# Five-buffer expert combination, gates and rotary half turn by transfers, and an earlier variance in a two-layer hybrid trunk

**Trace summary.** The page is one execution under the profiler, slowest core; times in us unless marked ns, Lnnn a source line. Parts: engine busy times, 40 slices in busy tenths (PEclk is TensorE's granted clock), DMA queues, the critical chain, the costliest instruction groups (busy, mean ns, idle before and its releaser), DMA issues.

```text
span 1640.8 us, 16698 instructions
## 1 busy us (share of the span) xinstructions
PE 1288.5 (79%) x6586; PEld 747.2 (46%) x6586; DVE 535.1 (33%) x1092; ACT 390.4 (24%) x753; POOL 277.0 (17%) x279
## 2 busy tenths in 40 slices
PE   3899997977996788988771799797799577777770
PEld 1456473454344444555440466544545444444430
DVE  3227446354114232121003276455512510000005
ACT  4310125301223122222113311441023211111113
POOL 4210110002000123232222016000000022222222
PEclk9799999978997799999995799899899589999995
DMA  9637310253654499999986021011000469999974
GB/s 351 239 132 268 119 55 26 72 172 107 218 179 183 150 418 417 385 417 380 408 365 230 0 77 33 23 52 58 32 14 26 179 260 417 409 409 403 395 281 193
DMA packets 71728, 350.88 MB, mean 214 GB/s; under 512 B 12957, under 2 KB 21787, under 8 KB 36712
## 3 DMA queue, kind: packets, MB, share of 16 engines
q1 hardware_dynamic: 56220, 316.78, 49.8%
q0 software_dynamic: 12704, 22.03, 3.7%
q10 hardware_dynamic: 2732, 11.08, 1.7%
HBM read 334.36 MB, written 31.20 MB: 223 GB/s over the span
## 4 chain that ended last, share of the span: by engine, by line
PE 55%; DMA 23%; DVE 11%; ACT 6%; issue 3%; SPq 1%; ACTq 0%; POOL 0%; POOLq 0%; DVEq 0%
DMA ring<-in_exp_up 20%; PE ps L1297 10%; PE ps L1244 9%; PE ps L1084 4%; PE ps L990 4%; PE ps L851 3%; PE ps L1041 3%; PE ps L1312 2%; PE ps L1011 2%; PE ps L1193 2%; DMA ring<-in_ada_w 2%; PE ps L904 1%; PE ps L1224 1%; PE ps L1091 1%; PE ps L942 1%
## 5 line engine op out<-in xcount | busy, mean ns | idle before, releaser
L1297 PE MATMUL ps<-ring,work 128*64 128x256 f32 x2176 | 254.1, 386 | 52.3 <-DMA ring<-in_exp_up 49.1
L1297 PEld LDWEIGHTS ps<-ring,work 128*64 128x64 f32 x2176 | 173.9, 139 | 156.5 <-issue 98.9
L1312 PE MATMUL ps<-ring,work 128*64 128x512 f32 x544 | 131.7, 605 | 26.1 <-DVE work L2160 21.5
L1244 PE MATMUL ps<-ring,yT 128*128 128x512 f32 x320 | 145.2, 604 | 0.8 <-issue 0.8
L2158 DVE TENSOR_TENSOR work<-work,ps 64x256 f32<-64x256 f32 x56 | 23.8, 424 | 345.4 <-ACT work L1668 345.4
L783 POOL DMA_INDIRECT y_scratch<-work,tabs x56 | 57.6, 1029 | 338.1 <-ACT work L1675 338.1
L1914 DVE SCALAR_TENSOR_TENSOR work<-work,prmT 128x655 f32<-128x655 f32 x120 | 97.7, 899 | 0.0
L778 POOL DMA_INDIRECT work<-h_scratch,tabs x60 | 61.7, 1028 | 194.8 <-issue 157.1
L1244 PEld LDWEIGHTS ps<-ring,yT 128*128 128x128 f32 x320 | 59.6, 193 | 75.1 <-issue 75.0
L1084 PE MATMUL ps<-hT,ring 128*128 128x512 f32 x192 | 88.6, 604 | 1.1 <-DVE ring L1929 1.1
L851 PE MATMUL ps<-ring,c_act 128*32 128x512 f32 x384 | 57.1, 670 | 20.9 <-DMA ring<-in_ada_w 18.9
(11 more groups left out here) (373 smaller groups left out, 1832.8 us busy)
## 6 DMA issues: line engine op xcount, KB each, us to landing
ring<-in_exp_gate SPq DMA_DIRECT2D x68, 1024.0 KB, 8.2
ring<-in_exp_up SPq DMA_DIRECT2D x68, 1024.0 KB, 12.8
ring<-in_exp_down SPq DMA_DIRECT2D x68, 1024.0 KB, 12.0
ring<-in_ada_w SPq DMA_DIRECT2D x48, 1024.0 KB, 4.8
ring<-in_w_in SPq DMA_DIRECT2D x16, 1024.0 KB, 6.4
work<-y_scratch SPq DMA_DIRECT2D x10, 1024.0 KB, 6.9
ring<-in_w_out SPq DMA_DIRECT2D x6, 1024.0 KB, 4.9
k_scratch<-yT ACTq DMA_DIRECT2D x4, 1280.0 KB, 8.2
```

The lines of the kernel that those rows point to most:

```text
L1244: last = mm(ps[:, (4, 6, 7, 0)[n % 4], :], yT[:, k, t * P:(t + 1) * P], wo[k // 2][:, k % 2, h * HALF:(h + 1) * HALF], start=(k == 0), sto ...
L1297: last = mm(ps[BR * q:BR * q + BR, 1, 0:FE], xe[:, s, kb, BR * h:BR * h + BR], w[:, q, k, :], start=(k == 0), stop=(k == KC - 1))
L1312: last = mm(ps[BR * h:BR * h + BR, 3, :], he[:, s, k, :], wd[:, k, HALF * h:HALF * h + HALF], start=(k == 0), stop=(k == 1))
```

**Starting point.**

| | before |
|---|---|
| median of 3 runs | 1636.85 us (1636.2 to 1646.84) |
| profiled execution, its time | 1642.63 us |
| its span | 1640.8 us |
| mean granted clock of TensorE | 0.909 |
| PE busy | 1288.5 us (79%) |
| DVE busy | 535.1 us (33%) |
| ACT busy | 390.4 us (24%) |
| POOL busy | 277.0 us (17%) |

**Task.**

```python
def trunk_layer(x, mods, n1, n2, mix_p, kf, attend, moe_p):
    sh1, sc1, g1, sh2, sc2, g2 = mods
    h = rmsnorm(x, n1) * (1 + sc1) + sh1
    y, k, v = token_mixers(h, *mix_p, kf, attend)   # conv | hyena | fourier | attention, then @ w_out
    x = x + g1 * y
    h = rmsnorm(x, n2) * (1 + sc2) + sh2
    x = x + g2 * hier_moe(h, *moe_p)                # each token: two of 32 experts, weighted
    return x, k, v

def apply_rope(x, cos, sin):                        # latent queries and keys
    x1, x2 = jnp.split(x, 2, axis=-1)
    return jnp.concatenate([x1 * c - x2 * s, x1 * s + x2 * c], axis=-1)

# conformer_conv, behind the depthwise convolution z
mu = jnp.mean(z, axis=-1, keepdims=True)
var = jnp.mean(jnp.square(z - mu), axis=-1, keepdims=True)
zn = (z - mu) * lax.rsqrt(var + EPS) * ln_g + ln_b
```

**Modification.**

- **Combination.** Five tile buffers in place of four. The reads are issued ahead of the next layer's first two weight units, ScalarE weighs two tiles ahead and loads its square-root table before the first, and VectorE multiplies every tile by the gate; GpSimd has no part.
- **Gates.** SyncE stores the gate rows to a scratch tensor and reads each pair back broadcast over 128 partitions. The matmuls and evictions go.
- **Half turn.** Four transfers of 32 partitions each move the raw queries and keys into ring buffer 0; the sign is in the sine table. The matmuls go, and the first output weight unit is loaded after the rotary work.
- **Variance.** The two pairs of variance matmuls stand after the third of six prompt projections, and square root, reciprocal and multiplications stand ahead of the prompt taps on ScalarE and VectorE.

The scratch tensor is `g_scratch` (layers, 2, 2, 2, 512); the tables lose `rot` and `pick`, and semaphore counts follow. The diff, cut to its core:

```diff
+        qkraw = at(work, 8192 - 2560, 3, T)
+        qkrot = at(ring[:, 0, :], 0, 3, LS)
...
-        ycomb = at(work, 0, 4, TOPK, D)
-        nfb = at(yflat, 0, D)
+        ycomb = [at(work, 2 * D * t, TOPK, D) for t in range(NT - 1)] + [at(yflat, 0, TOPK, D)]
+        nfb = at(hflat, 0, D)
...
             def out_unit(l, j):
                 if j == 0:
-                    sp.wait_ge(at_mm, nth(l, at_mm, 5))
+                    sp.wait_ge(at_rope, nth(l, at_rope, 3))
                 else:
...
+            def half_turns(l):
+                sp.wait_ge(at_ev, nth(l, at_ev, 6))
+                sp.wait_ge(at_mm, nth(l, at_mm, 5))
+                for b in range(4):
+                    sp.dma_start(qkrot[32 * b:32 * b + 32, :, :], qkraw[32 * (b ^ 1):32 * (b ^ 1) + 32, :, 0:LS]).then_inc(at_rot, 16)
+
+            def gates_out(l):
+                sp.wait_ge(mods_ok, nth(l, mods_ok, 8))
+                for r in range(2):
+                    for g in range(2):
+                        sp.dma_start(G_dram[l, r, g], grow[64 * r + g:64 * r + 64:32, l, :]).then_inc(gate_out, 16)
+
+            def gate_rows(l, r, dst):
+                src = G_dram[l, r].rearrange("(a g) h c -> a (g h c)", a=1).to_broadcast([P, 2 * D])
+                sp.dma_start(dst.rearrange("p g d -> p (g d)"), src).then_inc(gate_in, 16)
...
+                half_turns(l)
                 in_unit(l, 7)
                 out_unit(l, 0)
                 out_unit(l, 1)
                 out_unit(l, 2)
+                gates_out(l)
                 sp.wait_ge(hy_u, nth(l, hy_u, 7))
                 spectra(l, 0)
                 out_unit(l, 3)
...
+                sp.wait_ge(hy_y, nth(l, hy_y, 4))
+                sp.wait_ge(hy_y0, nth(l, hy_y0, 2))
+                sp.wait_ge(gate_out, nth(l, gate_out, 64))
+                gate_rows(l, 0, g1b)
+                if l == 0:
                     sp.wait_ge(hy_zn, nth(l, hy_zn, 4))
                     for p in range(33, 48):
                         ada_piece(p)
...
+                        if n == 2:
+                            gate_rows(l, 1, g2b)
...
-                if l + 1 < DEPTH:
-                    sp.wait_ge(d_y, turns * SLOTS)
-                    in_unit(l + 1, 0)
-                    in_unit(l + 1, 1)
-                else:
-                    sp.wait_ge(ro_w, l + 1)
+                if l + 1 == DEPTH:
                     sp.dma_start(nfb, io["norm_f_g"].rearrange("(a d) -> a d", a=1).to_broadcast([P, D])).then_inc(tab_in, 16)
+                sp.wait_ge(ro_w, l + 1)
+                sp.wait_ge(k_out, 16 * 2 * DEPTH)
                 for s in range(SLOTS):
                     sp.wait_ge(y_out[s], nth(l + 1, y_out[s], 0))
                     sp.wait_ge(d_yout[s], turns * 16 + 16)
                 yrow = Y_dram.rearrange("(t p k) d -> t p (k d)", p=P, k=TOPK)
                 for t in range(NT):
-                    if t >= 4:
-                        sp.wait_ge(st_sq, norm_event(l + 1, 0, t - 4) + 1)
-                    sp.dma_start(ycomb[:, t % 4, :, :].rearrange("p k d -> p (k d)"), yrow[t]).then_inc(yc_in[t % 4], 16)
+                    sp.dma_start(ycomb[t].rearrange("p k d -> p (k d)"), yrow[t]).then_inc(yc_in[t], 16)
+                if l + 1 < DEPTH:
+                    in_unit(l + 1, 0)
+                    in_unit(l + 1, 1)
...
-                for t in (0, 1, 3):
-                    g = 0 if t < 4 else 1
-                    pool.wait_ge(yc_sum, nth(l, yc_sum, t + 1))
-                    pool.tensor_tensor(ycomb[:, t % 4, 0, :], ycomb[:, t % 4, 0, :], g2b[:, g, :], ALU.mult).then_inc(yc_gate, 1)
...
-                for m in range(3):
-                    pe.wait_ge(at_ev, nth(l, at_ev, 4 if m < 2 else 6))
-                    src = qraw[:, m, 0:LS] if m < 2 else kraw[:, 0:LS]
-                    mm(ps[:, m, :], rot, src, start=True, stop=True).then_inc(at_rot, 1)
...
+                    if m == 2:
+                        pe.wait_ge(ln_sq, nth(l, ln_sq, 2))
+                        for c in range(2):
+                            mm(ps[:, 5, :], mean_c, csq[:, c, 0:LS], start=(c == 0), stop=(c == 1))
+                            var = mm(ps[:, 4, 0:CONV - LS], mean_c, csq[:, c, LS:CONV], start=(c == 0), stop=(c == 1))
+                        var.then_inc(ln_var, 1)
                 last.then_inc(hy_u, 1)
-                pe.wait_ge(ln_sq, nth(l, ln_sq, 2))
-                for c in range(2):
-                    mm(ps[:, 5, :], mean_c, csq[:, c, 0:LS], start=(c == 0), stop=(c == 1))
-                    last = mm(ps[:, 4, 0:CONV - LS], mean_c, csq[:, c, LS:CONV], start=(c == 0), stop=(c == 1))
-                last.then_inc(ln_var, 1)
...
-                def gates(r):
-
-                    for h in range(2):
-                        for g in range(2):
-                            mm(ps[:, (0, 1, 2, 6)[2 * h + g], :], pick[64 * r:64 * r + 64, 2 * h + g, :],
-                               grow[64 * r:64 * r + 64, l, :], start=True, stop=True).then_inc(gb_mm, 1)
-
-                pe.wait_ge(hy_zn, nth(l, hy_zn, 3))
-                gates(0)
                 pe.wait_ge(hy_zn, nth(l, hy_zn, 4))
                 pe.wait_ge(ya_ok, nth(l, ya_ok, 4))
-                pe.wait_ge(gb_ev, nth(l, gb_ev, 4))
...
-                gates(1)
...
+                act.wait_ge(ln_var, l + 1)
+                A(crs[:, 0:LS], ps[:, 5, :], ACT.Sqrt, bias=epsc[:, :]).then_inc(ln_rt, 1)
+                A(crs[:, LS:CONV], ps[:, 4, 0:CONV - LS], ACT.Sqrt, bias=epsc[:, :]).then_inc(ln_rt, 1)
                 act.wait_ge(hy_u, nth(l, hy_u, 1))
                 for m in range(6):
                     last = A(u[m][:, LS:T], ps[:, (3, 6)[m // 4], m % 4 * P:(m % 4 + 1) * P], ACT.Identity,
                              scale=tap(m, 1), bias=tap(m, 3))
                 last.then_inc(hy_u1, 1)
-                act.wait_ge(ln_var, l + 1)
-                A(crs[:, 0:LS], ps[:, 5, :], ACT.Sqrt, bias=epsc[:, :]).then_inc(ln_rt, 1)
-                A(crs[:, LS:CONV], ps[:, 4, 0:CONV - LS], ACT.Sqrt, bias=epsc[:, :]).then_inc(ln_rt, 1)
...
+                A(stat[:, 1, 0, 0:1], epsc[:, :], ACT.Sqrt)
                 act.wait_ge(ro_w, l + 1)
-                for t in range(NT + 3):
+
+                def weigh(t):
+
+                    act.wait_ge(yc_in[t], nth(l, yc_in[t], 16))
+                    A(ycomb[t][:, 0, :], ycomb[t][:, 0, :], ACT.Copy, scale=wgt[0][:, t:t + 1]).then_inc(yc_first, 1)
+
+                weigh(0)
+                weigh(1)
+                for t in range(NT + 2):
+                    if t + 2 < NT:
+                        weigh(t + 2)
+                    if l + 1 < DEPTH and 1 <= t <= NT:
+                        scaled_rows(l + 1, 0, t - 1)
+                    if l + 1 < DEPTH and t >= 2:
+                        modulate(l + 1, 0, t - 2, (4, 6)[t % 2])
                     if t < NT:
-                        act.wait_ge(yc_in[t % 4], nth(l, yc_in[t % 4], 16 * (t // 4 + 1)))
-                        A(ycomb[:, t % 4, 0, :], ycomb[:, t % 4, 0, :], ACT.Copy, scale=wgt[0][:, t:t + 1]).then_inc(yc_first, 1)
-                    if 1 <= t <= NT:
-                        act.wait_ge(x_new, nth(l, x_new, t))
-                        statistics(l + 1, 0, t - 1, ycomb[:, (t - 1) % 4, 1, :])
-                    if l + 1 < DEPTH:
-                        if 2 <= t < NT + 2:
-                            if t == 2:
-                                act.wait_ge(k_out, 32 * (l + 2))
-                            if t >= 4:
-                                act.wait_ge(n_mm, 2 * norm_event(l + 1, 0, t - 4) + 2)
-                            scaled_rows(l + 1, 0, t - 2)
-                        if t >= 3:
-                            modulate(l + 1, 0, t - 3, (4, 6)[(t - 3) % 2])
-
+                        act.wait_ge(x_new, nth(l, x_new, t + 1))
+                        statistics(l + 1, 0, t, ycomb[t][:, 1, :])
...
+                dve.wait_ge(at_rot, nth(l, at_rot, 64))
                 for m in range(3):
                     src, dst = (qraw[:, m, 0:LS], qrope[:, m, :]) if m < 2 else (kraw[:, 0:LS], krope[:, :])
-                    dve.wait_ge(at_rot, nth(l, at_rot, m + 1))
-                    V.tensor_tensor(ps[:, m, :], ps[:, m, :], rope[:, 1, :], ALU.mult)
+                    V.tensor_tensor(qkrot[:, m, :], qkrot[:, m, :], rope[:, 1, :], ALU.mult)
                     step(V.tensor_tensor(dst, src, rope[:, 0, :], ALU.mult))
-                    V.tensor_tensor(dst, dst, ps[:, m, :], ALU.add).then_inc(at_rope, 1)
+                    V.tensor_tensor(dst, dst, qkrot[:, m, :], ALU.add).then_inc(at_rope, 1)
...
+                dve.wait_ge(ln_rt, nth(l, ln_rt, 2))
+                step(V.reciprocal(crn[:, :], crs[:, :]))
+                for c in range(2):
+                    V.tensor_tensor(acc[:, c, :], acc[:, c, :], crn[:, :], ALU.mult).then_inc(ln_out, 1)
                 dve.wait_ge(hy_u1, nth(l, hy_u1, 1))
                 for which in (0, 2):
                     for m in range(6):
```

(102 more changed lines are left out.)

**Effect.** Change in run time: -1.2%.

| | before | changed |
|---|---|---|
| median | 1636.53 us (4 runs, 1632.69 to 1646.84) | 1620.12 us (4 runs, 1615.45 to 1620.37) |
| profiled execution, its time | 1642.63 us | 1620.06 us |
| its span | 1640.8 us | 1618.3 us |
| GpSimd busy | 277.0 us | 260.2 us |
| VectorE busy | 535.1 us | 541.5 us |

The ratio is 0.9883, with an interval of 0.9835 to 0.9932: faster by 16.4 us. The two profiled executions differ by 22.5 us, more than the medians, because that of before was some 6 us above its median. So the account goes by stages, of which most repeat within a few tenths of a microsecond, or shift by 1.3 to 1.9 us where TensorE's granted clock fell in another place, and not by whole spans. The expert stages don't repeat: that of layer 0 took between 310 and 315 us in the profiles of this study.

What follows compares the result with a forecast made beforehand. Where no weight transfer sets the pace, time leaving the chain of waits should leave the program's end. Gains of 11.5, 1.5, 2.5, 3.8 and 4.6 us made 24 us, hence 1613 us, 8 in 10 between 1605 and 1624.

Steps and rivals of the forecast that it cites:

- attention stage: Half turn by transfer and reciprocal under the prompt projections: first softmax starts about 2.3 us earlier in each layer.
- the combination: Between the layers and at the program's end: 11.5 us saved between the layers, about 1.5 us at the end.
- Ordering: Last scatter between layers takes 5.83 us beside two weight loads, 2.70 without; loads put behind the reads save about 3 us.
- Pace: Combination between the layers: with two tiles weighed ahead, about 5.3 us a tile on VectorE.
- GpSimd's share: Combination: GpSimd's multiplications stretch a 1.3 us VectorE sum to 2.37 us, so they move to VectorE.
- The gates: Before the output projection: without gate matmuls on TensorE, 2.5 us saved in layer 1, some 3.8 us in layer 0.
- the prediction's path to a slower kernel: Late prompt weights and gates cost some 8 us at each of four places, combination gains nothing: 1650 us; slower chance 0.02.
- A size: Half turn before the attention softmax: the four transfers should land about 3.5 us after their issue.
- A dependency: Attention stage: with the transfers landed, VectorE's rotary work should end as the means do.

**Why the prediction was right about the time and wrong about one of its sources.**

The time, 1620.12 us against 1613 forecast, lay in the range, and the direction was right; the gain was 16.4 us and not 24. That it stayed in the range is partly luck: the attention stages came out 10.0 us worse than forecast, and 4.4 us more than forecast came from the combination and from an output projection that was in no term.

**The main cause is the combination, and it was foreseen.** With the combination alone put back to four buffers, GpSimd's products and the old order of transfers, the kernel took 1638.9 us, 0.9994 of the kernel before: the whole net gain hangs on it. The forecast was 11.5 us between the layers and 1.5 us at the end; measured were 13.5 and 2.2.

- Ordering: that the scatter (5.83 us) was slowed by two weight loads was right. It took 2.13 us in the changed kernel and 5.98 with only the loads put ahead again, which cost 4.0 us of the stretch where about 3 had been counted (the medians differ by 2.0 us).
- Pace: the prediction had 5.3 us a tile, and it is 5.24. VectorE had waited 3.6 to 3.9 us in front of each of the last three sums for ScalarE's weighing; weighed two ahead, these sums wait no more, and the pace fell from 7.4 us.
- GpSimd's share: before, a VectorE sum beside a GpSimd product took 2.37 us and others 1.28. The Trainium skill, "SBUF — State Buffer", section "SBUF: two separate sides", says that a VectorE operation with two SBUF inputs and a GpSimd operation that reads SBUF lock each other out of a shared port pair. By that rule the two should stand in line, and the trace agrees: the sum was issued while a product ran, took 1.09 us longer, and ended 1.08 us after that product.

**The gates: right, and a term was missing.** Forecast were 2.5 us in layer 1 and 3.8 in layer 0; the gaps shrank by 2.5 and 3.4, and the 1 MB broadcasts cost nothing that shows. The gates weren't late either, as the prediction's path to a slower kernel had feared: the first broadcast landed 0.4 us before VectorE's first use of it in layer 0 and 13 us before in layer 1. Not forecast: layer 1's output projection became 1.7 us shorter, since its start now ran at a granted clock of 1.00 and not 0.79. With the gates alone by matmul again the kernel took 1627.72 us, 7.6 more, which is the sum of the three.

**The step that failed is that of the attention stage.** The prediction put 2.3 us of gain on each layer, from the half turn and the reciprocal together. It lost 3.2 us in layer 1. In layer 0 it lost 2.2, which the stretch behind it gave back, so that nothing was won or lost there (187.2 us before and 187.1 changed, from the q projections to the last spectral product). Two things were wrong in it.

- A size: the transfers were to land about 3.5 us after their issue. VectorE started on them 6.8 us after the first issue. SyncE takes 0.60 to 0.75 us for each, and the last took 4.63 us to land. No row of the kernel before stood behind the 3.5 us. So the rotary work did not end as the means do, but 6.1 us behind their matmuls. The prompt weights behind them came 1.26 us late for TensorE, and while GpSimd worked beside it VectorE took 1.39 and 2.02 us for rotary products that take 0.68 otherwise. VectorE began to subtract the means 25.3 us behind the q projections, against 20.9 with the half turn by matmul: 4.4 us later.
- A dependency: the prediction checked that work against the means and not against the variance behind them. VectorE does the rotary work first, then the means; ScalarE squares, and TensorE needs the squares in the middle of its own queue. There it stood for 2.40 us, and then ran the variance matmuls in 4.17 us instead of 2.2, at a granted clock of 0.59 against 1.00.

The runs show that it is this meeting, and neither part. In layer 1 the stage takes 116.08 us with the variance late again, 114.23 with the half turn by matmul, before 116.45, and with both parts as changed 119.68. With both kept and the means moved ahead of the rotary work it takes 115.92 us, and the kernel 1614.26: 5.9 us under the changed kernel, of which the stage in layer 1 is 3.8 and the clock in layer 0's output projection 1.8.

The forecast gain did not come without the meeting either. In that mended order the two parts together are worth 0.5 us of the stage in layer 1 and nothing in layer 0 (115.80 against 115.64), not 2.3 each. The transfers alone gave 0.4 us in layer 1: TensorE reached the means 1.65 us earlier, and the late prompt weights took 1.22 of that. The early variance alone, with the half turn by matmul, gave 2.2 us in the stage in layer 1 and nothing in layer 0. The granted clock decided much of that. In layer 0, half a Hyena projection in front of the first softmax took 5.05 us in that run, at 0.73, against 3.70 us at 1.00 in layer 1, behind the same 2.3 us of idle. In the mended order such halves took 5.27 us in layer 0 and 5.40 in layer 1, instead of 3.70. Why the clock fell in one place and not in the other no run shows.

**What stays open.** The stages add up to 18.4 us and the medians to 16.4; the expert stages, which differ by up to 5 us between profiles, may cover that, and no run separates it. How the 9.5 us of the combination that aren't the order of transfers split between weighing ahead, the earlier table load and GpSimd's products wasn't measured; that three of the sums lost waits of 3.6 to 3.9 us suggests the first, and isn't a proof.

**What to carry to other kernels.**

Two changes, each right alone, can meet in an in-order queue: when a matmul is moved up in TensorE's order, check that what it reads is ready under the new times of all other engines, not the old ones. Here the early variance needed VectorE's means, and the same change made them 4.4 us later; with the means first nothing waits for the rotary work, which fits in VectorE's wait for the square root. When a tile loop ends in waits for a neighbour, look at that engine's program order first: with two tiles weighed ahead, and GpSimd's part gone, a tile took 5.24 us and not 7.4, and weight loads that nobody waits for yet belong behind the reads that everybody waits for (4.0 us here). And a stage that became shorter is worth only what is left of it further on: layer 0's attention stage moved by 2.2 us and its last spectral product by 0.1.

**What the runs showed of the hardware that was not expected.**

- Four transfers of 192 KB within the core's memory, issued one behind the other, were usable 6.8 us after the first issue. Each issue held SyncE for 0.60 to 0.75 us; together they move 0.8 MB. The Trainium skill, "DMA: Bandwidth & Descriptors", section "Anatomy of one DMA — SWDGE (gpsimd) path", puts a fixed part of about 2.0 us on a transfer of GpSimd's path; these, issued from SyncE, took 2.83 us for the first and 4.63 for the last of them, and no run here has them on GpSimd's path.
- TensorE's clock fell where it had stood idle, and also where it hardly had. After an idle 2.40 us the next 4.2 us had a granted clock of 0.59, between the levels of 1.2 and 2.4 GHz. But it was also 0.79 for 8 us behind the gate matmuls (64 rows, 3.70 us, then 0.84 us idle), while 1.96 us of idle in the changed kernel were followed by 1.00. The two windows:

```profile
1021.70:1025.90 4.20, 4.18 (x10) 2.25 (x11) 0.00 (x0) 1.27 (x1) 0.00 (x0) 0.59 0.30 124
```

```profile
1015.80:1018.10 2.30, 2.30 (x11) 1.34 (x11) 0.69 (x1) 0.00 (x0) 0.00 (x0) 1.00 0.29 32
```

The first is the changed kernel's variance, the second the same matmuls with the means ahead of the rotary work.

- The same idle time was followed by either level. Near the start of layer 0's output projection TensorE stands for 2.0 to 2.1 us in every profile. Behind it the granted clock stayed at 1.00 in the kernel before and in four of the other runs; in the changed kernel, and in the runs with the old combination and with the gates by matmul, it was 0.84 to 0.88 over 12 us, and the projection took 1.8 us longer. The same stretch in the changed kernel and with the means ahead:

```profile
405.80:411.80 6.00, 6.00 (x18) 2.08 (x17) 0.00 (x0) 0.00 (x0) 0.00 (x0) 0.84 0.51 172
```

```profile
405.00:411.00 6.00, 6.00 (x21) 2.06 (x19) 0.00 (x0) 0.00 (x0) 0.00 (x0) 1.00 0.70 257
```
